# A two-layer decoder trunk: the compressed attention branch moved to the third tile, and the first token half finished among the later tiles

## The diff under test

The compressed branch becomes the third of 13 tiles. The tiles are ordered by token half, so that all branches of the first 128 tokens are done before the second 128; the first half's head norm, transposes and the output products that need it are placed among the later tiles, and so is the second convolution norm. The queries are scaled when they are split, and the maximum is negated in the reduction, so that a tile's maximum is one VectorE instruction instead of two. The copies of the transposed probabilities go from VectorE to ScalarE. Two PSUM banks get other users, with waits for them.

```diff
-def att_units():
+CMP = 2
+MS_COL = 496
+
+
+def att_tiles():
 
     out = []
-    for br in range(2):
-        for t in range(TT):
+    for t in range(TT):
+        for br in range(2):
             for g in range(NG):
                 n = NPAIR // (t + 1)
                 for part in range(t + 1):
                     out.append((br, t, g, range(part * n, part * n + n), t + 1))
+    out.insert(CMP, None)
     return out
 
 
-ATT = att_units()
-
-O_READY = [2, 6, 8, 12, 13, 14]
+ATT = att_tiles()
+N_ATT = len(ATT)
+PV_PER_LAYER = N_ATT + 1
+
+
+def pv_count(n):
+
+    return n + 1 + (n >= CMP)
+
+
+O_ORDER = [(0, 0), (2, 0), (2, 1), (1, 0), (0, 1), (1, 1)]
+O_PV = [pv_count(1), CMP + 1, CMP + 2, pv_count(4), pv_count(8), pv_count(12)]
+O_EXP = [2, CMP + 1, CMP + 1, 5, 9, 13]
+FIRST_OF = {0: 0, 1: 2}
 
 CREDIT = 1
+
+OUT_LAST = (3, 7)
+MIX_ORDER = [(0, 0), (1, 0), (4, 0), (5, 0), (6, 0), (7, 0), (2, 0), (3, 0), (4, 1), (5, 1), (6, 1), (7, 1)]
+MIX_AT = {jt: n for n, jt in enumerate(MIX_ORDER)}
...
-        CMP_BANK = (7, 2)
+        CMP_BANK, HEADS_BANK = (2, 3), (3, 6)
...
-                                               ACT.Exp, bias=nmax[:, n % 2, j:j + 1], scale=SCALE,
+                                               ACT.Exp, bias=nmax[:, n % 2, j:j + 1],
                                                accum_out=rsum[:, br, t, NPAIR * g + h:NPAIR * g + h + 1])
                 ins.then_inc(exp_done, 1)
+
+            def copy_pT(L, n):
+                act.wait_ge(pT_done, N_ATT * L + n + 1)
+                if n >= 2:
+                    act.wait_ge(pv_done, PV_PER_LAYER * L + pv_count(n - 2))
+                width = 512 if n != CMP else 2 * P
+                rows = P if n != CMP else NH * NBLK
+                nc.scalar.activation(probsT[n % 2][0:rows, 0:width], bank[6 + n % 2][0:rows, 0:width], ACT.Copy).then_inc(pT_copied, 1)
+
+            def cmp_exp(L):
+                act.wait_ge(max_done, N_ATT * L + CMP + 1)
+                flat = probs[CMP % 2][:, 0:TT * NH * NBLK]
+                nc.scalar.activation(flat, flat, ACT.Exp).then_inc(exp_done, 1)
+
+            def heads_high(L, t):
+                act.wait_ge(mixT_done, 2 * L + t + 1)
+                for j in range(4):
+                    mix_high(4 + j, xh[:, 4 + j, P * t:P * (t + 1)], bank[HEADS_BANK[t]][:, P * j:P * (j + 1)])
...
-                    nc.scalar.activation(dst.rearrange("p i n -> p (i n)"), src[:], ACT.Copy).then_inc(qkT_hi, 1)
+                    nc.scalar.activation(dst.rearrange("p i n -> p (i n)"), src[:], ACT.Copy,
+                                         scale=SCALE if b < 2 else 1.0).then_inc(qkT_hi, 1)
...
+                copy_pT(L, 0)
                 conv_square(L, 0)
                 tanh(L, 1)
-                between = {2: [lambda: split_hi(act, L, 15)], 3: [lambda: copy_c(L, 1)], 4: [lambda: split_hi(act, L, 16)],
-                           5: [lambda: conv_init(L, 1)], 6: [lambda: split_hi(act, L, 17)], 7: [lambda: roots_high(L, 0)],
-                           8: [lambda: split_hi(act, L, 18)], 9: [lambda: mix_conv(L, 0)], 10: [lambda: conv_square(L, 1)],
-                           11: [lambda: split_hi(act, L, 19)]}
-                for n in range(2, 12):
-                    exps(L, n)
+                between = {2: [lambda: split_hi(act, L, 15)], 3: [lambda: copy_c(L, 1), lambda: roots_high(L, 0)],
+                           4: [lambda: split_hi(act, L, 16)], 5: [lambda: conv_init(L, 1)], 6: [lambda: mix_conv(L, 0)],
+                           7: [lambda: conv_square(L, 1), lambda: split_hi(act, L, 17)], 8: [lambda: split_hi(act, L, 18)],
+                           9: [lambda: heads_high(L, 0), lambda: roots_high(L, 1)], 10: [lambda: split_hi(act, L, 19)],
+                           11: [lambda: mix_conv(L, 1)], 12: [lambda: split_hi(act, L, 20)]}
+                for n in range(2, N_ATT):
+                    if n == CMP:
+                        cmp_exp(L)
+                    else:
+                        exps(L, n)
+                    copy_pT(L, n - 1)
                     for step in between.get(n, []):
                         step()
-                act.wait_ge(max_done, N_ATT * L + 13)
-                flat = probs[0][:, 0:TT * NH * NBLK]
-                nc.scalar.activation(flat, flat, ACT.Exp, scale=SCALE).then_inc(exp_done, 1)
-                roots_high(L, 1)
-                split_hi(act, L, 20)
-                mix_conv(L, 1)
-                for t in range(TT):
-                    act.wait_ge(mixT_done, 2 * L + t + 1)
-                    for j in range(4):
-                        mix_high(4 + j, xh[:, 4 + j, P * t:P * (t + 1)], bank[6 + t][:, P * j:P * (j + 1)])
-
-                act.wait_ge(pv_done, 14 * L + 14)
+                copy_pT(L, N_ATT - 1)
+                heads_high(L, 1)
+
+                act.wait_ge(pv_done, PV_PER_LAYER * (L + 1))
...
-                for pair in range(2):
-                    conv_root_of(L, pair, chain)
-                for t in range(TT):
-                    pool.wait_ge(att_ss, 2 * L + t + 1)
-                    root(chain, mstat[:, t, :], mstat[:, t, :], 1e-6, 1.0 / HEAD, mroot[:, t, :], neg_half[:].to_broadcast([P, NH]), att_root)
+                conv_root_of(L, 0, chain)
+                heads_root(L, 0, chain)
+                conv_root_of(L, 1, chain)
+                heads_root(L, 1, chain)
...
-                chain.mark(V.tensor_reduce(smax[:, n, 0:nh], bank[n % 2][:].rearrange("p (h k) -> p h k", h=nh), AX.X, ALU.max))
-                chain.wait()
-                V.tensor_scalar(nmax[:, n % 2, 0:nh], smax[:, n, 0:nh], -SCALE, None, ALU.mult).then_inc(max_done, 1)
-
-            def copy_pT(L, n):
-                dve.wait_ge(pT_done, N_ATT * L + n + 1)
-                if n >= 2:
-                    dve.wait_ge(pv_done, 14 * L + n - 1)
-                width = 512 if n < 12 else 2 * P
-                rows = P if n < 12 else NH * NBLK
-                V.tensor_copy(probsT[n % 2][0:rows, 0:width], bank[6 + n % 2][0:rows, 0:width]).then_inc(pT_copied, 1)
+                V.tensor_reduce(nmax[:, n % 2, 0:nh], bank[n % 2][:].rearrange("p (h k) -> p h k", h=nh), AX.X, ALU.max,
+                                negate=True).then_inc(max_done, 1)
+
+            def cmp_softmax(L, chain):
+                dve.wait_ge(s_done, N_ATT * L + CMP + 1)
+                dve.wait_ge(pT_done, N_ATT * L + CMP - 1)
+                p, b = probs[CMP % 2], bank[CMP % 2]
+                flat = p[:, 0:TT * NH * NBLK].rearrange("p (h c) -> p h c", c=NBLK)
+                sc = p[:, 0:TT * NH * NBLK].rearrange("p (t h c) -> p t h c", t=TT, h=NH)
+                scores = b[:, 0:TT * NH * NBLK].rearrange("p (t h c) -> p t h c", t=TT, h=NH)
+                for t in range(TT):
+                    ins = V.tensor_tensor(sc[:, t], scores[:, t], bcast(cst[:, C_MA + NBLK * t:C_MA + NBLK * (t + 1)], 1,
+                                                                        [P, NH, NBLK]), ALU.add)
+                chain.mark(ins)
+                chain.wait()
+                chain.mark(V.tensor_reduce(cmax[:], flat, AX.X, ALU.max))
+                chain.wait()
+                V.tensor_tensor(flat, flat, bcast(cmax[:], 2, [P, TT * NH, NBLK]), ALU.subtract).then_inc(max_done, 1)
+
+            def cmp_sums(L, chain):
+                dve.wait_ge(exp_done, N_ATT * L + CMP + 1)
+                sc = probs[CMP % 2][:, 0:TT * NH * NBLK].rearrange("p (t h c) -> p t h c", t=TT, h=NH)
+                for t in range(TT):
+                    ins = V.tensor_reduce(rsum[:, 2, t].rearrange("p (g i) -> p i g", g=NG),
+                                          sc[:, t].rearrange("p (i g) c -> p i g c", g=NG), AX.X, ALU.add)
+                chain.mark(ins)
+                chain.wait()
+                for t in range(TT):
+                    ins = V.tensor_tensor(sc[:, t], sc[:, t], bcast(cst[:, C_M01 + NBLK * t:C_M01 + NBLK * (t + 1)], 1,
+                                                                    [P, NH, NBLK]), ALU.mult)
+                ins.then_inc(cmp_p, 1)
...
-                copy_pT(L, 0)
                 hidden(L, 1, chain)
-                maxima(L, 2, chain)
-                copy_pT(L, 1)
+                cmp_softmax(L, chain)
                 split_lo(V, L, 13)
                 dve.wait_ge(cmp_done, 2 * L + 2)
                 V.tensor_tensor(vbd, bcast(bank[3][0:NH * NBLK, 384:384 + HEAD], 1, [NH * NBLK, NH, HEAD]),
                                 bcast(cst[0:NH * NBLK, C_BM:C_BM + NH], 2, [NH * NBLK, NH, HEAD]), ALU.mult).then_inc(cmp_copied, 1)
+                cmp_sums(L, chain)
+                copy_squares(L, 0)
                 between = {2: [lambda: combine(L, 0, chain), lambda: split_lo(V, L, 14)],
-                           3: [lambda: copy_squares(L, 0), lambda: split_lo(V, L, 15)], 4: [lambda: conv_gate(L, 1)],
-                           5: [lambda: split_lo(V, L, 16)],
```

(211 more changed lines are left out.)

11 lines of the change are left out of this document (3 added, 8 removed).

## The program it belongs to

```python
for i in range(DEPTH):                       # 2 layers, 256 tokens, width 1024
    proj = x @ w_in[i]
    (b_g, c_g, h, q, kc, vc, k_s, v_s, k_w, v_w, gates) = jnp.split(proj, split_points, axis=-1)
    conv_out = b_g * _causal_dwconv(c_g * h, short_conv_w[i])
    ...                                      # rotary embedding of q, kc, k_s, k_w
    # three attention branches of 8 heads: compressed keys (15 blocks), selected, window
    attn_out = _nsa(q, kc, vc, k_s, v_s, k_w, v_w, gates, ...)
    mixed = _head_rmsnorm(jnp.concatenate([conv_out, attn_out], -1), head_norm_g[i])
    x = _layer_norm(ALPHA * x + mixed @ w_out[i], ln1_g[i], ln1_b[i])
    u = _causal_dwconv(x @ w_up[i], ffn_conv_w[i]) + ffn_conv_b[i]
    val, gate = u[..., :D_FF], u[..., D_FF:]
    x = _layer_norm(ALPHA * x + (jax.nn.silu(gate) * val) @ w_down[i], ln2_g[i], ln2_b[i])
```

## The kernel as it stood

| | |
|---|---|
| median of 3 runs | 740.5 us (740.48 to 742.39) |
| the profiled execution | 740.1 us, its span 738.3 us |
| TensorE matmul busy | 689.9 us (93%) |
| VectorE busy | 497.4 us (67%) |
| ScalarE busy | 340.1 us (46%) |
| GpSimd busy | 154.3 us (21%) |
| chain of work that ended last | PE 85%, DVE 9%, DMA 2% |

### Its profile

The page is one execution under the profiler, slowest core; times in us unless marked ns, Lnnn a source line. Parts: engine busy times, 40 slices in busy tenths (PEclk is TensorE's granted clock), DMA queues, the critical chain, the costliest instruction groups (busy, mean ns, idle before and its releaser), DMA issues.

```text
span 738.3 us, 11893 instructions
## 1 busy us (share of the span) xinstructions
PE 689.9 (93%) x4790; PEld 629.5 (85%) x4790; DVE 497.4 (67%) x705; ACT 340.1 (46%) x478; POOL 154.3 (21%) x54
## 2 busy tenths in 40 slices
PE   3999999876999999999999999996889999999995
PEld 2899999755999999999878999984689999999994
DVE  3555768868776666666596457788677766666646
ACT  4553634414555555445345444453237544455520
POOL 0000010130124444440000000104002544444400
PEclk9999999997999999999999999999879999999998
DMA  9971343141764445555437243431365655454301
GB/s 300 299 228 59 115 172 115 58 169 52 240 225 171 171 172 189 201 198 202 139 115 257 86 126 128 147 114 60 112 227 173 229 199 197 173 171 170 114 0 57
DMA packets 87099, 116.85 MB, mean 158 GB/s; under 512 B 5182, under 2 KB 73488, under 8 KB 87056
## 3 DMA queue, kind: packets, MB, share of 16 engines
q1 hardware_dynamic: 85328, 110.81, 44.4%
q10 hardware_dynamic: 1728, 5.44, 2.1%
HBM read 115.19 MB, written 1.05 MB: 157 GB/s over the span
## 4 chain that ended last, share of the span: by engine, by line
PE 85%; DVE 9%; DMA 2%; issue 1%; POOL 1%; ACT 1%; ACTq 0%; DVEq 0%; POOLq 0%; SPq 0%
PE bank L1064 26%; PE bank L1066 26%; PE bank L1065 26%; PE bank L1146 3%; DVE ring_lo L280 2%; PE bank L1133 1%; DMA x_tok<-in_x 1%; PE bank L1082 1%; DVE x_tok L862 1%; DMA raw<-in_w_in 1%; PE bank L1125 1%; DVE stats L846 1%; DVE x_tok L844 1%; DVE x_tok L870 1%; DVE xl L690 1%
## 5 line engine op out<-in xcount | busy, mean ns | idle before, releaser
L1064 PE MATMUL bank<-xh,ring_hi 128*128 128x256 f32 x896 | 257.5, 287 | 1.3 <-DVE xl L690 1.3
L1065 PE MATMUL bank<-xl,ring_hi 128*128 128x256 f32 x896 | 255.3, 285 | 0.0
L1066 PE MATMUL bank<-xh,ring_lo 128*128 128x256 f32 x896 | 255.3, 285 | 0.0
L280 DVE TENSOR_TENSOR ring_lo<-raw,ring_hi 128x2048 fp32r<-128x2048 f32 x104 | 237.1, 2284 | 25.9 <-ACT ring_hi L276 23.7
L276 ACT ACTIVATE ring_hi<-raw 128x2048 fp32r<-128x2048 f32 x104 | 198.0, 1909 | 25.1 <-DMA raw<-in_w_up 12.8
L1064 PEld LDWEIGHTS bank<-xh,ring_hi 128*128 128x128 f32 x896 | 173.9, 194 | 3.0 <-issue 2.0
L1065 PEld LDWEIGHTS bank<-xl,ring_hi 128*128 128x128 f32 x896 | 173.8, 194 | 0.8
L1066 PEld LDWEIGHTS bank<-xh,ring_lo 128*128 128x128 f32 x896 | 173.7, 194 | 0.0
L640 POOL COPY step_par<-ffn_par 128x16 f32 (+1 forms) x22 | 124.7, 5673 | 189.3 <-DVE work L883 189.3
L883 DVE SCALAR_TENSOR_TENSOR work<-bank,step_par,work 128x255 f32<-128x255 f32 (+1 forms) x176 | 72.7, 475 | 110.6 <-ACT work L487 110.6
L487 ACT ACTIVATE work<-bank,step_par 128x256 f32<-128x256 f32 x88 | 44.8, 560 | 138.1 <-PE bank L1066 116.9
(11 more groups left out here) (166 smaller groups left out, 747.1 us busy)
## 6 DMA issues: line engine op xcount, KB each, us to landing
raw<-in_w_up SPq DMA_DIRECT2D x44, 1024.0 KB, 5.1
raw<-in_w_in SPq DMA_DIRECT2D x22, 1024.0 KB, 5.1
raw<-in_w_down SPq DMA_DIRECT2D x22, 1024.0 KB, 5.2
raw<-in_cmp_w SPq DMA_DIRECT2D x8, 1024.0 KB, 5.7
raw<-in_w_out SPq DMA_DIRECT2D x8, 1024.0 KB, 4.8
qkv<-in_ln_g ACTq DMA_DIRECT2D x4, 512.0 KB, 3.7
qkv<-in_ln_b ACTq DMA_DIRECT2D x4, 512.0 KB, 5.6
x_tok<-in_x ACTq DMA_DIRECT2D x2, 512.0 KB, 6.7
```

What stands on the lines that cost most here:

```text
L280: eng.tensor_tensor(ring_lo[slot_of(L, u)][:], raw[raw_of(L, u)][:], ring_hi[slot_of(L, u)][:].bitcast(fp32), ALU.subtract).then_inc(split ...
L1064: pe.matmul(dst, ah, bh, start=start, stop=False, **kw)
L1065: pe.matmul(dst, ah, bl, start=False, stop=False, **kw)
L1066: return pe.matmul(dst, al, bh, start=False, stop=stop, **kw)
```

## Timing with the edit

The kernel now needs 1.4% more time.

The changed kernel takes 752.2 us (median of 10 runs, 750.72 to 756.4) against 740.49 us (10 runs) of the kernel before: a ratio of 1.0142, 95% interval 1.0111 to 1.0174. It is 11.7 us slower. The execution profiled here took 753.42 us, with a span of 751.6 us.

The account below looks back on a forecast made before the run. TensorE was taken as the bound: 6.6 us idle per layer less 1.9, 2.2 and 2.0 leaves 0.5, at most 2.5; with 2 to 3 us for the clock, some 4 us together, giving 736 us, range 727 to 742.

Parts of the forecast that it names:

- TensorE bounds the kernel, the change removes none of its products, and what can be won is its idle time: Attention tails of both layers: TensorE's idle time, about 13 us in all, is the ceiling of the direct gain.
- 0.5 to 2.5 us of idle time won per layer: Attention tail: 6.6 us idle less 1.9, 2.2 and 2.0 leaves 0.5 us, at most 2.5, per layer.
- The wait for the last heads: Attention tail: TensorE's wait for the last heads' copies and remainders, 1.90 us, was to stay.
- The new wait for the first normalisation: VectorE starts it after the last heads' remainders; TensorE, with 21 products left, waits an estimated 2.2 us per layer.
- The stalls allowed for in the tiles: Early compressed softmax, and late tiles without convolution products to hide VectorE's work: 2 us per layer allowed.
- The lower clock behind the tail may recover, 2 to 3 us in all: Behind the attention tail: granted clock of 0.91 may recover in part, adding 2 to 3 us of gain in all.
- The strongest way to a slower kernel, stalls in every late tile, 743 us: Late tiles: VectorE's work and ScalarE's added copies stall each, 3 us more per layer than allowed; chance of slower 0.18.

## Looking back

### Why the prediction was wrong

The forecast was 736 us, faster; the kernel takes 752.2 us and is slower, outside the range of 727 to 742. The main cause of the outcome is the clock granted to TensorE: the same 4,790 matmuls keep it busy 705.8 us instead of 689.9, because it runs at 1.2 GHz instead of 2.4 over new stretches, above all in the late attention tiles of both layers.

- *TensorE bounds the kernel, the change removes none of its products, and what can be won is its idle time.* This is the step that failed. It took the time of the products themselves as fixed and put no term for it into the sum. The same 4,790 products took 15.9 us more, 705.8 us in place of 689.9, because the clock fell among the attention tiles, where it had not fallen before. Counting 1 less the granted clock, times the length of each window of 10 us, the tiles lost 22.3 us of clock, 18.9 of it in the late ones. The forecast did not ask what kept the clock up there; most likely it was TensorE's wide products in between. The change takes the last convolution products from the eighth tile to the sixth and puts 24 products of 30 columns among the first tiles.
- *0.5 to 2.5 us of idle time won per layer.* The number came out, in part by luck: idle time fell from 48.4 to 45.8 us, 1.3 us per layer, from terms that missed in both directions. The wait for the last heads, which was to stay at 1.90 us, is 1.62 us in the first layer. The new wait for the first normalisation, forecast at 2.2 us, is 1.01 us. The stalls allowed for in the tiles, 2.0 us per layer, are the waits for exponentials, which rose from 1.3 to 7.0 us in the two layers, so 2.9 us per layer. And the gain does not stand apart from the clock: in the changed kernel with one maximum put ahead in VectorE's order, TensorE was busy 8.9 us less and its idle time was 48.4 us again. A slower TensorE may simply wait less for the others; that is argued here and not shown.
- *The lower clock behind the tail may recover, 2 to 3 us in all.* Mis-sized: the stretch behind the tail lost 5.2 us of clock in the first layer, as before, and 5.1 us in the second, where it had lost 6.9. It is the one place where the forecast looked at the clock.
- *The strongest way to a slower kernel, stalls in every late tile, 743 us.* The place was right, the cause only in part: this way asked for stalls of 5 us per layer, 3 more than the 2.0 allowed, and they came to 2.9, or 5.7 us in all. The clock made nearly three times as much, 15.9 us, mostly out of the same tiles.

What shows the cause: 32 products of 128 rows and 512 columns added to the late tiles, some 7 us of work with no use, kept the clock at 1.00 from 120 to 140 us and from 490 to 500 us, and lowered TensorE's busy time by 2.7 us against the changed kernel. The time went from 752.2 to 749.3 us, a difference that is not settled by itself. The added products also filled a wait of 1.34 us, so this run does not say whether the clock was held by their size or by the work in place of the wait.

Which part of the change brings the fall about is shown only in part. The emptied late tiles are the likely one: the kernel before, with nothing altered but the short convolution's products done two tiles earlier, by the sixth tile, takes 754.95 us, 1.0214 times its time. But in its profiled execution, the fastest of four, the loss is nearly equally clock (5.6 us of busy time) and waits (4.8 us), and the emptied tiles themselves waited and kept 1.00; the clock fell behind them. The copies moved to ScalarE are not to blame: back on VectorE the kernel takes 755.4 us and the clock falls at the same places. VectorE's order has its share: with one maximum put ahead of the convolution taps and norm, the kernel takes 747.4 us, 1.0048 times the kernel before, against 1.0142, and what is left of the longer span is busy time, 7.0 us.

Still open is what sets off each single fall. In the early tiles it came with no wait in the rows, after products of few columns or few rows; in the late tiles after such products and a wait of 1.34 us, at once in the first layer and some 2 us later in the second; and in the kernel before with its pieces moved, a longer stretch of both passed without a fall. In the late tiles no run had the small products without a wait, or the wait without the small products. A try to keep the early fall away by mixing convolution products into the compressed scores moved it from 88.8 to 94.4 us, and the kernel took 753.7 us, 1.0114 times the kernel before.

### What to carry to other kernels

Before wide products are moved out of a stretch of small ones, ask what they did there besides their own work: here they covered the waits, and where they were put back as extra products TensorE's clock stayed up. Busy time is to be compared, not only idle time: the same count of matmuls with more busy time is a clock that fell, and the windows' clock column says where. When an engine's order puts a long step ahead of the small one that others wait for, moving the small one ahead is the cheap repair to try first.

### What the runs showed of the hardware

The clock can fall while TensorE is hardly idle. At 88.8 us of the changed kernel products go from a spacing of 0.12 us to 0.21 behind 24 products of 30 columns and four transposes, with no wait in the rows and 9.88 us busy of the window's 10; the second layer repeats it at 454 us. The Trainium skill, on the page "TensorE: Matmul & The Clock Gate", section "HAM oscillation — how this bites in real kernels", ties the fall to gaps in which TensorE is idle; these rows show one without such a gap, and the measurement decides. The 24 products alone do not bring it: in the kernel before they run from 134.25 to 136.73 us, behind six output products of 512 columns, and the clock stays at 1.00; with the convolution pieces of that kernel done earlier, the same row passes without a fall in the first layer and has one at its end, at 501 us, in the second.

The reverse is there as well: in the kernel before, TensorE was busy only 5.78 of 10 us from 150 to 160 us, with output products of 512 columns between its waits, and kept 1.00.

The same kernel is granted different clocks from one execution to the next. The kernel before spans 737.7 to 738.8 us at a mean clock of 0.98, and 746.7 to 748.3 us in those executions that had 0.967: about 9 us for 0.013, with the program unchanged.
